# Gates and two output projections by token in 512-column blocks, with the merged result turned before the last projection

**Profile.** How to read it: one execution, slowest core, us unless ns; L and a number is a source line. 1 busy time by engine, 2 the same in 40 slices (tenths; PEclk the granted TensorE clock), 3 DMA queues, 4 the chain that set the end, 5 groups by cost and what they waited for, 6 DMA issues and landing times.

```text
span 1576.5 us, 24077 instructions
## 1 busy us (share of the span) xinstructions
PE 1552.0 (98%) x9052; PEld 1357.9 (86%) x9052; DVE 1200.1 (76%) x1079; ACT 976.0 (62%) x972; POOL 82.5 (5%) x82
## 2 busy tenths in 40 slices
PE   7999999999999999999999999999999999999998
PEld 7999999899998999999788888888888888888886
DVE  5586675555445487675789998989989899898996
ACT  4563545544445564645577777777777777677774
POOL 3012100000000112100000000000000000000000
PEclk9999999999999999999999999999999999999999
DMA  7334553554554334555479998899989999899993
GB/s 273 134 117 172 191 189 145 178 189 185 186 187 160 108 134 160 187 189 213 160 270 373 365 358 340 343 371 357 365 328 349 375 358 367 327 349 373 348 374 128
DMA packets 57236, 404.98 MB, mean 257 GB/s; under 512 B 6848, under 2 KB 6976, under 8 KB 8656
## 3 DMA queue, kind: packets, MB, share of 16 engines
q1 hardware_dynamic: 56016, 399.77, 67.5%
q0 software_dynamic: 1152, 4.26, 0.9%
HBM read 402.96 MB, written 1.05 MB: 256 GB/s over the span
## 4 chain that ended last, share of the span: by engine, by line
PE 94%; DVE 3%; ACT 2%; issue 1%; DMA 0%; DVEq 0%; SPq 0%; POOL 0%; ACTq 0%
PE ps L1589 29%; PE ps L1591 28%; PE ps L1590 28%; PE ps L2143 1%; PE ps L1656 1%; PE ps L1860 1%; ACT whi L889 1%; DVE wlo L981 1%; PE ps L1776 0%; ACT whi L501 0%; DVE wlo L1490 0%; PE ps L1672 0%; DMA h<-x 0%; PE ps L1922 0%; PE ps L2104 0%
## 5 line engine op out<-in xcount | busy, mean ns | idle before, releaser
L1490 DVE TENSOR_TENSOR wlo<-raw_e,whi 128x2048 fp32r<-128x2048 f32 x261 | 597.6, 2292 | 73.3 <-ACT whi L889 65.6
L889 ACT ACTIVATE whi<-raw_e 128x2048 fp32r<-128x2048 f32 x261 | 499.3, 1914 | 56.2 <-PE ps L1591 43.4
L981 DVE TENSOR_TENSOR wlo<-raw,whi 128x2048 fp32r<-128x2048 f32 x113 | 266.7, 2364 | 134.8 <-ACT whi L501 134.5
L501 ACT ACTIVATE whi<-raw 128x2048 fp32r<-128x2048 f32 x113 | 216.3, 1915 | 103.8 <-PE ps L1591 103.0
L1589 PE MATMUL ps<-whi,xn_r 128*128 128x512 f32 x696 | 278.6, 400 | 0.6 <-issue 0.6
L1591 PE MATMUL ps<-wlo,xn_r 128*128 128x512 f32 x696 | 272.3, 391 | 0.0
L1590 PE MATMUL ps<-whi,o_both 128*128 128x512 f32 x696 | 271.3, 390 | 0.0
L1589 PE MATMUL ps<-u_hi,whi 128*128 128x256 f32 x912 | 260.4, 286 | 0.5 <-DVE wlo L981 0.5
L1590 PE MATMUL ps<-u_hi,wlo 128*128 128x256 f32 x912 | 258.0, 283 | 0.0
L1591 PE MATMUL ps<-u_lo,whi 128*128 128x256 f32 x912 | 257.9, 283 | 0.0
L1589 PEld LDWEIGHTS ps<-u_hi,whi 128*128 128x128 f32 x912 | 174.8, 192 | 5.9 <-issue 3.1
(11 more groups left out here) (334 smaller groups left out, 2022.9 us busy)
## 6 DMA issues: line engine op xcount, KB each, us to landing
raw_e<-units SPq DMA_DIRECT2D x264, 1024.0 KB, 4.9
raw<-units SPq DMA_DIRECT2D x115, 1024.0 KB, 4.9
xtok<-mem POOLq DMA_DIRECT2D x2, 1024.0 KB, 5.5
xc<-gain_rows POOLq DMA_DIRECT2D x4, 512.0 KB, 6.4
h<-x SPq DMA_DIRECT2D x2, 512.0 KB, 4.6
out<-xn SPq DMA_DIRECT2D x1, 512.0 KB, 2.7
out<-xn SPq DMA_DIRECT2D x2, 256.0 KB, 2.6
wdt<-w_dt SPq DMA_DIRECT2D x1, 64.0 KB, 5.1
```

What stands on the lines that cost most here:

```text
L501: act.activation(whi[:, u % HL, :], raw_at(u), ACT.Copy).then_inc(hi_made, 1)
L889: act.activation(whi[:, (MOE0 + j) % HL, :], raw_e[:, (RAW + j) % RAW_E, :], ACT.Copy).then_inc(hi_made, 1)
L981: dve.tensor_tensor(out=wlo[:, u % HL, :], in0=raw_at(u), in1=whi[:, u % HL, :].bitcast(F32), op=ALU.subtract).then_inc(lo_made, 1)
L1490: dve.tensor_tensor(out=wlo[:, (MOE0 + j) % HL, :], in0=raw_e[:, (RAW + j) % RAW_E, :], in1=whi[:, (MOE0 + j) % HL, :].bitcast(F32), op=AL ...
```

**Timings so far.**

| what | us |
|---|---|
| median of the runs | 1577.47 |
| lowest of the runs | 1577.28 |
| the profiled execution's own time | 1578.19 |
| its span | 1576.5 |
| TensorE matmuls busy (98% of the span) | 1552.0 |
| VectorE busy (76%) | 1200.1 |
| ScalarE busy (62%) | 976.0 |
| TensorE's idle time ahead of matmuls in the first 700 us, the five largest entries | 8.1, 3.2, 0.8, 0.6, 0.3 |
| one ScalarE copy of a 128x512 block to `u_hi` | 0.63 |
| one VectorE subtraction of a 128x512 block to `u_lo` | 0.68 |
| VectorE's decay products of the second chunk end at / TensorE starts on them at (layer 0) | 145.22 / 146.43 |

**Reference program.**

```python
u = rmsnorm(h, norm_mix[i])
proj = u @ w_in[i]
z, xbc, dt_raw, qkv, g_ssd, g_sb = jnp.split(proj, offsets, axis=-1)
y_ssd = ssd_branch(z, xbc, dt_raw, ...)        # 256 x 1024
y_sb = stick_breaking_attention(qkv)           # 256 x 512
merged = (jax.nn.sigmoid(g_ssd) * (y_ssd @ w_ssd_o[i])
          + jax.nn.sigmoid(g_sb) * (y_sb @ w_sb_o[i]))
h = h + merged @ w_out[i]
```

**Patch.** The gates and the projections `ssdo` are computed in the wide form by token, a pair of units at a time, and `sbo` by token too. `merged` then has tokens on its partitions; TensorE turns it by 16 transposes per layer, in four groups of four (a half of the features, a tile of 128 tokens), each into one PSUM bank, from which ScalarE makes `u_hi` and VectorE `u_lo` for `wout`. The order of reads and of `feed` on ScalarE and VectorE follows. `add_gated` and the `wout` sums call `wide_result`, which is unchanged and stands ahead of the diff; the new semaphore `merged_turned` and the numbers of the pairs are left out.

```diff
@@ -80,8 +80,8 @@
 
 
 BY_DVE = ("sbo", "ssdo", "wout", "xo")
-WIDE = ("v", "z", "wout")
-WIDE_PAIRS = 5
+WIDE = ("v", "ga", "gb", "z", "ssdo", "wout")
+WIDE_PAIRS = 11
 
 
 def parts_of(n, j):
@@ -231,14 +231,15 @@
 
         xdt = xpad[:, 0:NT * D].rearrange("p (t f) -> p t f", t=NT)
         prev = xpad[:, NT * D:NT * D + 512]
-        merged = xpad[:, 0:KD * S].rearrange("p (k s) -> p k s", k=KD)
+        merged = xpad[:, 0:NT * D].rearrange("p (t f) -> p t f", t=NT)
         xconv = xpad[:, :].rearrange("p (c s) -> p c s", c=CT)
         decay = xc[:, 0:8, :].rearrange("p a (b t) -> p (a b) t", t=P)
         atri_hi = m_hi[:, :, :].rearrange("p a (b t) -> p (a b) t", t=P)
         atri_lo = m_lo[:, :, :].rearrange("p a (b t) -> p (a b) t", t=P)
         va = zs[:, :, :]
-        gated = zs[:, :, :].rearrange("p t f -> p (t f)")[:, 0:512].rearrange("p (a b) -> p a b", a=2)
-        ga = sbw[:, :, :, :].rearrange("p a b c -> p (a b c)")[:, 0:KD * S].rearrange("p (k s) -> p k s", k=KD)
+        gated = zs[:, 0, :]
+        gate_a = sbw[:, :, :, :].rearrange("p a b c -> p (a b c)")[:, 0:NT * D].rearrange("p (t f) -> p t f", t=NT)
+        gate_b = flat(gb).rearrange("p (t f) -> p t f", t=NT)
         xdte = flat(gb)[:, 0:D]
         yoff = flat(gb)[:, D:2 * D]
         kx, qx = xc[:, 0:4, :], xc[:, 4:8, :]
@@ -678,15 +680,16 @@
                 y_out(2)
                 y_out(3)
 
-                def gate(name, j):
-                    o = result(l, name, j)
-                    if name == "gb" and j < 2:
-                        act.wait_ge(st_ps, l + 1)
-                    if name == "gb" and j >= 2:
-                        act.wait_ge(yoff_added, l + 1)
-                    act.activation((ga if name == "ga" else gb)[:, 2 * j:2 * j + 2, :],
-                                   o.rearrange("p (a b) -> p a b", a=2), ACT.Tanh,
-                                   scale=0.5).then_inc(out_read_act, 1)
+                def gate(name, p):
+
+                    for t in range(NT):
+                        o = wide_result(l, name, p, t)
+                        if name == "gb" and t == 0:
+                            act.wait_ge(st_ps, l + 1)
+                        if name == "gb" and t == 1:
+                            act.wait_ge(yoff_added, l + 1)
+                        act.activation((gate_a if name == "ga" else gate_b)[:, t, 512 * p:512 * p + 512], o, ACT.Tanh,
+                                       scale=0.5).then_inc(out_read_act, 1)
 
                 def decays(c):
                     act.wait_ge(seg, 2 * l + c + 1)
@@ -696,10 +699,10 @@
                                    ACT.Exp).then_inc(decayed, 1)
 
                 act.wait_ge(sb_y, 4 * l + 4)
-                gate("ga", 0)
+                feed(UNIT_OF[l, "ga", 0] + 2)
                 for n in range(1, 5):
                     silu(n)
-                gate("ga", 1)
+                gate("ga", 0)
                 act.wait_ge(b_turned, l + 1)
                 act.activation(btok[:, :], ps[:, 6, 0:P], ACT.Copy).then_inc(b_tok, 1)
                 if l:
@@ -708,17 +711,17 @@
                     act.wait_ge(x_turned, 4 * l + r + 1)
                     act.activation(xtok[:, r // 2, (r % 2) * 512:(r % 2) * 512 + 512], ps[:, 2 + r, :],
                                    ACT.Copy).then_inc(x_tok, 1)
-                gate("ga", 2)
+                feed(UNIT_OF[l, "ga", 2] + 2)
                 act.preload_act_table_set(SET_EXP_TANH)
                 decays(0)
-                gate("ga", 3)
+                gate("ga", 1)
                 act.wait_ge(st_ps, l + 1)
                 act.activation(prev, ps[:, 2, :], ACT.Copy).then_inc(st_out, 1)
+                feed(UNIT_OF[l, "gb", 0] + 2)
                 gate("gb", 0)
+                decays(1)
+                feed(UNIT_OF[l, "gb", 2] + 2)
                 gate("gb", 1)
-                decays(1)
-                gate("gb", 2)
-                gate("gb", 3)
 
                 act.preload_act_table_set(SET_SILU)
                 for p in range(2):
@@ -740,12 +743,19 @@
                 act.wait_ge(mem_in, 16 * (l + 1))
                 squares(l, N_MEM, xtok)
 
-                for j in range(4):
-                    feed(UNIT_OF[l, "ssdo", j] + (3 if j < 3 else 2))
-                    act.wait_ge(merged_sum, 4 * l + j + 1)
-                    act.activation(u_hi[:, 2 * j:2 * j + 2, :], merged[:, 2 * j:2 * j + 2, :], ACT.Copy,
+                def merged_out(p, t):
+                    act.wait_ge(merged_turned, 4 * l + 2 * p + t + 1)
+                    act.activation(u_hi[:, 4 * p:4 * p + 4, P * t:P * t + P],
+                                   ps[:, 6 + t, :].rearrange("p (k c) -> p k c", k=4), ACT.Copy,
                                    scale=0.5).then_inc(merged_hi, 1)
+
+                feed(UNIT_OF[l, "wout", 0])
+                merged_out(0, 0)
+                merged_out(0, 1)
+                feed(UNIT_OF[l, "wout", 1])
+                merged_out(1, 0)
                 turn_hi(l, N_MEM, m_hi)
+                merged_out(1, 1)
                 feed(UNIT_OF[l, "wout", 3] + 2)
 
                 squares(l, N_XA, h, lambda t: (out_read_dve, out_reader(OUT_NO[l, "wout", 2, t])[1]))
@@ -1249,10 +1259,9 @@
                         dve.wait_ge(half_unit, 4 * l + j + 1)
                     else:
                         dve.wait_ge(unit_used, UNIT_OF[l, "sbo", j] + 1)
-                    o = ps[:, OUT_NO[l, "sbo", j, part] % 2, :]
-                    f = 4 * j + 2 * part
-                    dve.scalar_tensor_tensor(merged[:, f:f + 2, :], gb[:, f:f + 2, :], 1.0,
-                                             o.rearrange("p (a b) -> p a b", a=2), ALU.add,
+                    c = slice(512 * j, 512 * j + 512)
+                    dve.scalar_tensor_tensor(merged[:, part, c], gate_b[:, part, c], 1.0,
+                                             ps[:, OUT_NO[l, "sbo", j, part] % 2, :], ALU.add,
                                              ALU.mult).then_inc(out_read_dve, 1)
 
                 gated_sb(0, 0)
@@ -1265,30 +1274,33 @@
 
                 normalise(l, N_MEM, xtok)
 
-                def merged_lo_half(j):
-                    dve.wait_ge(merged_hi, 4 * l + j + 1)
-                    dve.scalar_tensor_tensor(u_lo[:, 2 * j:2 * j + 2, :], merged[:, 2 * j:2 * j + 2, :], 0.5,
-                                             u_hi[:, 2 * j:2 * j + 2, :].bitcast(F32), ALU.mult,
+                def merged_lo_out(p, t):
+                    dve.wait_ge(merged_hi, 4 * l + 2 * p + t + 1)
+                    c = slice(P * t, P * t + P)
+                    dve.scalar_tensor_tensor(u_lo[:, 4 * p:4 * p + 4, c], ps[:, 6 + t, :].rearrange("p (k c) -> p k c", k=4),
+                                             0.5, u_hi[:, 4 * p:4 * p + 4, c].bitcast(F32), ALU.mult,
                                              ALU.subtract).then_inc(merged_lo, 1)
 
-                for j in range(4):
-                    o = result(l, "ssdo", j)
-                    part = gated
-                    if j == 0:
+                def add_gated(p, t):
+                    o = wide_result(l, "ssdo", p, t)
+                    c = slice(512 * p, 512 * p + 512)
+                    if p == t == 0:
                         dve.wait_ge(z_mul, 4 * l + 4)
                     else:
-                        dve.wait_ge(merged_sum, 4 * l + j)
-                    dve.scalar_tensor_tensor(part, ga[:, 2 * j:2 * j + 2, :], 1.0,
-                                             o.rearrange("p (a b) -> p a b", a=2), ALU.add,
-                                             ALU.mult).then_inc(out_read_dve, 1)
-                    dve.wait_ge(out_read_dve, out_reader(OUT_NO[l, "ssdo", j, 0])[1])
-                    dve.tensor_tensor(out=merged[:, 2 * j:2 * j + 2, :], in0=merged[:, 2 * j:2 * j + 2, :],
-                                      in1=part, op=ALU.add).then_inc(merged_sum, 1)
-                    if j < 3:
-                        feed(UNIT_OF[l, "ssdo", j] + 3)
-                    if j:
-                        merged_lo_half(j - 1)
-                merged_lo_half(3)
+                        dve.wait_ge(merged_sum, 4 * l + 2 * p + t)
+                    dve.scalar_tensor_tensor(gated, gate_a[:, t, c], 1.0, o, ALU.add, ALU.mult).then_inc(out_read_dve, 1)
+                    dve.wait_ge(out_read_dve, out_reader(OUT_NO[l, "ssdo", 2 * p, t])[1])
+                    dve.tensor_tensor(out=merged[:, t, c], in0=merged[:, t, c], in1=gated, op=ALU.add).then_inc(merged_sum, 1)
+
+                add_gated(0, 0)
+                add_gated(0, 1)
+                feed(UNIT_OF[l, "wout", 0])
+                merged_lo_out(0, 0)
+                merged_lo_out(0, 1)
+                add_gated(1, 0)
+                add_gated(1, 1)
+                merged_lo_out(1, 0)
+                merged_lo_out(1, 1)
                 turn_lo(l, N_MEM, m_hi, m_lo)
 
                 for p in range(2):
@@ -1615,23 +1627,27 @@
```

(100 more changed lines are left out.)

**After the run.** New time over old: 1.0096, so slower.

The changed kernel takes 1592.68 us (median; 1590.93 to 1593.72) against 1577.38 us before: ratio 1.0096, 95% interval 1.0083 to 1.0108. One of the four runs of the kernel before took 8829.29 us, far above its other three (1577.07 to 1577.47), and it tells nothing of the change. The change makes the kernel slower by 15.3 us where 4 us were forecast; the range ended at 1585 us. Its profiled execution took 1593.72 us at a span of 1592.0 us.

A forecast was written before the change was run, and what follows sets the result against it. The prediction took TensorE to bound the kernel (94% of the chain of waits its own work). Its terms, -8.8 (units) + 3.8 (transposes) + 9.0 (new wait) = +4.0 us, gave 1581.5 us, range 1573.5 to 1585.

The forecast's parts named there:

- the new wait at the output projection: Output projection: TensorE stands still while VectorE, blocked on the last transposes, finishes 9.9 us of work; 4.5 us a layer, +9.0 us.
- the gates' order should cost nothing: Gates: the new order adds no time, since stick-breaking gates, decays and their products had 1.2 us of slack.
- the saving of a unit in the wide form: Gates, SSD and stick-breaking output projections: 5.45 us a unit instead of 5.76, 0.31 us x 28 units = 8.8 us saved.
- 16 transposes at 1.9 us a layer: TensorE's 16 new transposes in each layer: 1.9 us a layer, together 3.8 us added.
- The other outcome that the forecast named: Blocked stretch hides behind TensorE's queue, no wait appears; transposes and shorter units alone give 1572.5 us; no separate chance given.

**Why the prediction was wrong.**

The main cause of the 15.3 us is two new waits of TensorE in each layer, together 12.0 us, and the half clock that follows three of these four waits, 4.4 us. With both waits taken away by moving two instruction groups, and nothing else of the change undone, the kernel took 1575.5 us, 2.0 us less than before. With the waits filled by useless matmuls, so that only the idleness was gone, it took 1588.3 us. From 1575.5 the length of the waits leads to 1588.3 (12.7 us), and the half clock from there to 1592.7 (4.4 us).

Point by point:

- Right: the new wait at the output projection. It was read from VectorE's order in the code and from durations in the trace before: the last transposes, a copy and a subtraction, eight blocks, two weight remainders and a sum, 9.9 us in all, against one unit of 5.45 us of TensorE's work. 4.5 us a layer was forecast; 4.15 us was measured in each. With the last transposes ahead of the first unit of that projection the wait was gone and the kernel took 1580.0 us.
- Wrong, the step that failed first: that the gates' order should cost nothing. The forecast looked at one chain alone, the decays and their products, where indeed no wait came. The wait was in the first gate unit. The form by feature writes one bank for a whole unit and touches the other bank only with the next; the wide form wants the second bank in the middle of its first unit, 2.8 us in. That bank still held the last conv unit's result, which ScalarE copied at 96.50, behind an exponential (92.55), a table load (93.38) and a weight copy (94.68). The same copy stood at 96.48 in the kernel before, where nobody needed it yet. That is 1.85 us in each layer, 3.7 us. With the copy moved ahead of the exponential the wait was gone and the kernel took 1588.5 us.
- Wrong, because missing from the sum: what idleness does to TensorE's clock. The forecast priced a wait at its length and put a slower clock behind it at nothing. The granted clock fell to 0.50 (1.2 GHz) behind both waits at the output projection and behind the first of the two in the gates, and stayed there for 3.4 to 5.0 us of matmuls. With the waits filled it stayed at 1.00 and the time fell by 4.4 us.
- Wrong in size: the saving of a unit in the wide form. The 0.31 us forecast was the difference of one unit by feature (5.76 us) and the mean of four wide ones in a row (5.45 us), read where units follow each other without other work between, and gave 8.8 us in all. In place, with other work between the units, a unit of either form is dearer, and the difference is smaller: with both waits taken away the second gate unit took 5.71 us against 5.94 before. Layer 0 gained 3.3 us, so about 6.6 us in both if layer 1 gained as much.
- Right in size, in part by luck: 16 transposes at 1.9 us a layer (1.87 measured). The 1.91 us was the length of one record of 16 in a row; from its start to the next matmul's those took 1.67 us (213.83 to 215.50 in the kernel before). The new ones stand in two places behind other work, at 0.79 and 1.08 us.
- The other outcome that the forecast named, no wait and 1572.5 us by transposes and shorter units alone, did not come. Its sign was right: with both waits taken away the kernel is faster than before, at 1575.5 us.

The sum as it should have been: -6.6 (units) + 3.7 (transposes) + 0.7 (a longer wait for a weight remainder) + 8.3 + 3.7 (waits) + 4.4 (half clock) = 14.2 us, of 15.3 measured. Some 0.6 of the rest is how a wait is counted: the profile lets it begin at a matmul's modelled end, 0.39 us behind its start, while the next one would have started after 0.23. From start to start the two waits cost 4.53 and 2.24 us in place of 0.23 each, 12.6 us in both layers. The last 0.5 us stays open.

**What to carry to other kernels.**

A form that uses two PSUM banks (the buffers that TensorE writes its results to) in one unit asks for the second one half a unit in: for the first unit of such a stretch, look up who still reads that bank, and when. A group placed between two units on the bounding engine holds up everything behind it in the in-order streams of its readers, so count from its end through all that stands there to the next bank that must come free. Price a wait of the bounding TensorE at its length and the half clock that may follow, here 4.4 us on 12.0; filling the wait with useless matmuls shows that share by itself.

**What the runs showed of the hardware.**

Behind an idle stretch of 1.85 us in dense work the granted clock fell to 0.50 at 97.5 us (in the changed kernel and in the one with only the transposes moved), while behind the equal one at 580.7 us in layer 1 it stayed at 1.00; why the two differ is open. Around idle stretches of 4.15 us the low clock lasted from 3.4 to 6.8 us, in the longer cases with up to 1.9 us of it inside the wait, and which layer had the longer one changed from kernel to kernel. Matmuls at half clock stand in the profile as busy time, so the busy share of TensorE (98% before and after) does not show them. The changed kernel's four runs spread over 2.8 us at mean clocks of 0.994 to 0.997, those with the waits filled over 1.3 us, all at 0.999. The Trainium skill, page "TensorE: Matmul & The Clock Gate", section "Part 1: The HAM clock gate (the "warmup" mystery)", says that the number of slow matmuls at a kernel's start varies from run to run; behind the waits within a kernel the traces here show the like: 0, 9 and more matmuls at half clock.
